# A hybrid decoder step: the state space groups written out, a group's norm spread over three projections, the chunk's triangle as an fp32r product ahead of the turns

## The edit

- The loop over groups 1 to 7 is written out on TensorE, VectorE, ScalarE and POOL (SP's stays).
- The previous group's norm is spread: the norm of third j is done in projection j (j = 0, 1, 2). TensorE takes its mean after the projection's *second* third, VectorE does reciprocal and products there, before the last `raw_in`, and the low part after the convolution.
- POOL adds the two halves of `vsq` (`vadd`), so the mean is one product where it was two.
- In looped groups four of the eight weight subtractions move from POOL to VectorE (`low`), one behind each convolution.
- `s1` makes the decay matrix ahead of the turns, and the triangle and the identity are fp32r in place of bf16. `pe.wait_ge(w_ready)` and `bt_ready` move behind it, with the turns.

```diff
-        cut = sb("cut", [P, L], BF16)
-        cut_s = sb("cut_s", [NS, NS], BF16)
+        cut = sb("cut", [P, L], F32R)
+        cut_s = sb("cut_s", [NS, NS], F32R)
...
 # TensorE, proj
                         dense(c, j % 2, FULL, xhi, xlo, c)
-                        if j == 0 and n_vsum:
-                            vsum(g - 1, c)
+                        if n_vsum and j < NC and c == 1:
+                            vsum(g - 1, j)
 # TensorE, s1
-                    if c == 0:
-                        pe.wait_ge(xs_ready, 4 * g + 4)
-                    else:
-                        pe.wait_ge(w_ready, n)
-                        pe.wait_ge(bt_ready, n)
-                    for j in range(3):
-                        turn(t_bank[0:L, j * P:(j + 1) * P], xs[:, j, t0:t0 + L])
-                    pe.matmul(t_bank[0:l, 3 * P:3 * P + l], xs[:, 2, t0:t0 + l], xs[:, 3, t0:t0 + l],
-                              start=True, stop=True).then_inc(s1_done, 1)
                     wait(pe, e_done, n)
...
-                    pe.matmul(bc_bank[0:l, 0:HG * l], identb[0:l, 0:l], ctm, start=True, stop=False)
+                    pe.matmul(bc_bank[0:l, 0:HG * l], identr[0:l, 0:l], ctm, start=True, stop=False)
...
                     mm.then_inc(bc_done, 1)
+                    if c == 0:
+                        pe.wait_ge(xs_ready, 4 * g + 4)
+                    else:
+                        pe.wait_ge(w_ready, n)
+                        pe.wait_ge(bt_ready, n)
...
 # TensorE, vsum
-                pe.wait_ge(v_sq, 3 * g + c + 1)
+                pe.wait_ge(v_add, 3 * g + c + 1)
...
-                for j in range(2):
-                    mm = pe.matmul(m_bank[:, 0:TC], mean_w[:], vsq[:, j, :], start=j == 0, stop=j == 1)
-                mm.then_inc(v_sum, 1)
+                pe.matmul(m_bank[:, 0:TC], mean_w[:], vsq[:, 0, :], start=True, stop=True).then_inc(v_sum, 1)
...
-            with pe.Fori(1, NG) as g:
+            for g in range(1, NG):
                 group(g, False)
...
 # ScalarE, group
+                if not first:
+                    vnorm_a(g - 1, 0)
                 for j in range(4):
...
+                    if not first:
+                        if j > 0:
+                            silu(g, j - 1)
+                        if j < NC:
+                            vnorm_b(g - 1, j)
+                            vnorm_c(g - 1, j)
                     split(u + j + 2, j % 2, xa + 3 * j + 3)
-                    if j > 0:
+                    if first and j > 0:
                         silu(g, j - 1)
...
 # VectorE
+            def low(u, slot):
+                dve.wait_ge(w_hi, u + 1)
+                dve.wait_ge(w_lo, u + 2)
+                dve.tensor_tensor(wlo[:, slot, :], stage[:, slot, :], whi[:, slot, :].bitcast(F32), ALU.subtract)\
+                    .then_inc(w_lo, 1)
...
                         raw_in(g, j, c, first)
-                        if not first and j == 0:
-                            vnorm(g - 1, c)
+                        if not first and j < NC and c == 1:
+                            vnorm(g - 1, j)
...
                     dve.nop().then_inc(r_conv, 1)
+                    if not first:
+                        low(U_SSD + 8 * g + j, j % 2)
+                        if j < NC:
+                            vnorm_lo(g - 1, j)
...
 # POOL, group
+                    if not first:
+                        if j == 0:
+                            vadd(g - 1, 0)
+                        if j < 2:
+                            vadd(g - 1, j + 1)
                     pool.wait_ge(r_kept, 12 * g + 3 * j + 3)
...
-                    split(u + j + 2, j % 2)
+                    if first:
+                        split(u + j + 2, j % 2)
...
+            def vadd(g, c):
+                pool.wait_ge(v_sq, 3 * g + c + 1)
+                pool.tensor_tensor(vsq[:, 0, :], vsq[:, 0, :], vsq[:, 1, :], ALU.add).then_inc(v_add, 1)
```

More of the change, by code:

```diff
@@ L335, in hybrid_step @@
         s3_done, yg_ready, v_ready = sem("s3_done"), sem("yg_ready"), sem("v_ready")
+        v_add = sem("v_add")
         v_sq, v_sum, v_root, v_inv, v_norm, v_hi, v_lo = (sem(x) for x in (
@@ L1008, in s1 @@
                     mm.then_inc(bc_done, 1)
+                    if c == 0:
[3 more added lines that the diff above has]
+                        pe.wait_ge(bt_ready, n)
+                    for j in range(3):
+                        turn(t_bank[0:L, j * P:(j + 1) * P], xs[:, j, t0:t0 + L])
+                    pe.matmul(t_bank[0:l, 3 * P:3 * P + l], xs[:, 2, t0:t0 + l], xs[:, 3, t0:t0 + l],
+                              start=True, stop=True).then_inc(s1_done, 1)
                 def s2(c):
@@ L1436, in group @@
                 xa = A_SSD if first else A_SSD + 42 * g - 24
+                if not first:
+                    vnorm_a(g - 1, 0)
                 for j in range(4):
-                    for c in range(NC):
-                        if j == 0 and not first:
-                            if c == 0:
-                                vnorm_a(g - 1, 0)
-                            vnorm_b(g - 1, c)
-                        if j == 0 and not first:
-                            vnorm_c(g - 1, c)
+                    if not first:
[4 more added lines that the diff above has]
+                            vnorm_c(g - 1, j)
                     split(u + j + 2, j % 2, xa + 3 * j + 3)
-                    if j > 0:
+                    if first and j > 0:
                         silu(g, j - 1)
@@ L1530, in _ @@
             group(0, True)
-            with act.Fori(1, NG) as g:
+            for g in range(1, NG):
                 group(g, False)
@@ L2010, in _ @@
             group(0, True)
-            with dve.Fori(1, NG) as g:
+            for g in range(1, NG):
                 group(g, False)
@@ L2015, in _ @@
                 vnorm(NG - 1, c)
+                vnorm_lo(NG - 1, c)
                 if c:
@@ L2048, in _ @@
                                     pattern=[[1, L]], channel_multiplier=-1))
-            step(pool.memset(cut[:], 0.0))
-            step(pool.affine_select(out=cut[:], in_=cut[:], compare_op=ALU.is_ge, fill=NEG, base=0,
+            step(pool.memset(cut[:].bitcast(F32), 0.0))
+            step(pool.affine_select(out=cut[:], in_=cut[:].bitcast(F32), compare_op=ALU.is_ge, fill=NEG, base=0,
                                     pattern=[[1, L]], channel_multiplier=-1))
@@ L2273, in _ @@
             group(0, True)
-            with pool.Fori(1, NG) as g:
+            for g in range(1, NG):
                 group(g, False)
             phase_end(pool, 1)
+            for c in range(NC):
+                vadd(NG - 1, c)
             ffn(N_FFN1, U_FFN1)
```

18 lines of the change are left out of this document (10 added, 8 removed).

## The program it belongs to

```python
xbc = silu(causal_dwconv(concat([conv_hist, xbc]), conv_w, conv_b))      # width 4
acs = jnp.cumsum(dt * A, axis=2)
diff = acs[:, :, :, None] - acs[:, :, None, :]
decay = jnp.exp(jnp.where(causal, diff, -jnp.inf))
cb = jnp.einsum('bclgn,bcsgn->bclsg', Cm, Bm)
w = cb[..., None] * decay * dt[:, :, None]
y_diag = jnp.einsum('bclsgr,bcsgrp->bclgrp', w, x)
...
v = y * jax.nn.silu(z)
v = v.reshape(bt, L, N_GROUPS, D_INNER // N_GROUPS)
v = v * lax.rsqrt(jnp.mean(v * v, axis=-1, keepdims=True) + EPS)
out = (v.reshape(bt, L, D_INNER) * norm_g) @ w_out
```

## Where the time went without the edit

| | |
|---|---|
| three runs, median (lowest to highest) | 3433.74 us (3428.95 to 3435.48) |
| the profiled execution, its own time | 3429.95 us |
| its span in the trace | 3428.2 us |
| mean granted TensorE clock | 0.977 of full |
| VectorE, ScalarE, POOL busy | 45%, 25%, 30% of the span |
| mixer, from group 1's first product to group 7's last | about 1432 to 2526 us |

### One profiled run, no edit

How to read it: one execution, slowest core, us unless ns; L and a number is a source line. 1 busy time by engine, 2 the same in 40 slices (tenths; PEclk the granted TensorE clock), 3 DMA queues, 4 the chain that set the end, 5 groups by cost and what they waited for, 6 DMA issues and landing times.

```text
span 3428.2 us, 51155 instructions
## 1 busy us (share of the span) xinstructions
PE 3282.0 (96%) x19217; PEld 3098.3 (90%) x19217; DVE 1548.6 (45%) x2692; ACT 866.5 (25%) x1546; POOL 1036.8 (30%) x895
## 2 busy tenths in 40 slices
PE   7999999999999988899999999999979999999998
PEld 7994999999999977788888889898869999999997
DVE  3007253332223376557575756556566333222334
ACT  4226131111111122322323233222223111111112
POOL 5124252322223232233323232323324222222320
PEclk9999999999999998899999999999989999999999
DMA  3110111111111111020111111110201111111111
GB/s 118 37 37 18 37 44 46 46 43 43 43 43 43 43 31 44 21 63 23 55 40 38 46 32 46 46 51 27 63 15 38 47 45 43 43 43 43 43 43 59
DMA packets 224671, 147.95 MB, mean 43 GB/s; under 512 B 6658, under 2 KB 206434, under 8 KB 224480
## 3 DMA queue, kind: packets, MB, share of 16 engines
q1 hardware_dynamic: 224344, 145.90, 14.4%
q10 hardware_dynamic: 176, 0.02, 0.0%
HBM read 131.18 MB, written 15.44 MB: 43 GB/s over the span
## 4 chain that ended last, share of the span: by engine, by line
PE 83%; DVE 8%; issue 3%; ACT 2%; DMA 2%; POOL 1%; DVEq 0%; POOLq 0%; ACTq 0%; SPq 0%
PE bank L606 69%; PE bank L597 3%; DVE arena L1814 2%; PE bank L1016 2%; PE bank L1021 1%; PE bank L1022 1%; PE bank L1053 1%; PE bank L1059 1%; DMA arena<-in_state_ssm 1%; PE bank L1001 1%; DVE arena L1657 1%; DVE arena L1818 1%; PE bank L755 1%; DMA out_ss_s<-arena 1%; PE bank L765 1%
## 5 line engine op out<-in xcount | busy, mean ns | idle before, releaser
L606 PE MATMUL bank<-xhi,whi 128*128 128x368 f32 x3840 | 1298.0, 338 | 56.7 <-DVE arena L1943 30.6
L606 PE MATMUL bank<-xlo,whi 128*128 128x368 f32 x3840 | 1284.2, 334 | 0.0
L606 PE MATMUL bank<-xhi,wlo 128*128 128x368 f32 x3840 | 1280.7, 334 | 0.0
L2071 POOL TENSOR_TENSOR wlo<-stage,whi 128x1024 fp32r<-128x1024 f32 x220 | 538.5, 2448 | 1464.1 <-ACT whi L1172 1464.0
L606 PEld LDWEIGHTS bank<-xhi,whi 128*128 128x128 f32 x3840 | 735.5, 192 | 73.6 <-issue 31.8
L606 PEld LDWEIGHTS bank<-xlo,whi 128*128 128x128 f32 x3840 | 734.6, 191 | 3.4 <-issue 0.3
L606 PEld LDWEIGHTS bank<-xhi,wlo 128*128 128x128 f32 x3840 | 734.1, 191 | 0.0
L606 PE MATMUL bank<-ahi,whi 128*128 128x368 f32 x1440 | 494.7, 344 | 10.5 <-DVE h L1928 6.2
L606 PE MATMUL bank<-alo,whi 128*128 128x368 f32 x1440 | 477.1, 331 | 0.0
L606 PE MATMUL bank<-ahi,wlo 128*128 128x368 f32 x1440 | 476.8, 331 | 0.0
L1172 ACT ACTIVATE whi<-stage 128x1024 fp32r<-128x1024 f32 x220 | 231.3, 1051 | 807.0 <-PE bank L606 807.0
(11 more groups left out here) (221 smaller groups left out, 2908.8 us busy)
## 6 DMA issues: line engine op xcount, KB each, us to landing
stage<-in_ssd_w_in SPq DMA_DIRECT2D x48, 512.0 KB, 4.1
stage<-in_ffn_w_gate SPq DMA_DIRECT2D x44, 512.0 KB, 3.8
stage<-in_ffn_w_up SPq DMA_DIRECT2D x44, 512.0 KB, 3.8
stage<-in_ffn_w_down SPq DMA_DIRECT2D x44, 512.0 KB, 3.6
stage<-in_cf_w_pw SPq DMA_DIRECT2D x24, 512.0 KB, 3.9
arena<-in_state_ssm SPq DMA_DIRECT2D x16, 512.0 KB, 4.7
out_ss_s<-arena SPq DMA_DIRECT2D x16, 512.0 KB, 3.2
stage<-in_ssd_w_out SPq DMA_DIRECT2D x16, 512.0 KB, 3.6
```

The source lines that it names most:

```text
L606: mm = pe.matmul(bank[b][:, 0:TC], w[:, slot, w0:w0 + P], x[:, k, cs], start=n == 0, stop=n == 3 * len(offs) - 1)
L2071: pool.tensor_tensor(wlo[:, slot, :], stage[:, slot, :], whi[:, slot, :].bitcast(F32), ALU.subtract)\
```

## Measured

The edit saved 2.3% of the run time.

The kernel before took 3433.32 us (median of 4 runs, 3428.95 to 3435.48), the changed one 3353.77 us (4 runs, 3347.98 to 3357.14). The ratio is 0.9768, with a 95% interval of 0.9755 to 0.978: 80 us or 2.3% less. The forecast was 3348 us. The changed kernel's profiled execution took 3356.73 us, its span is 3354.9 us and its mean granted clock 0.984 of full (0.977 before).

A forecast was written before the change was run, and what follows sets the result against it. TensorE, busy 96% of the span, was taken as the bound. Terms 27.2+17.9+13.0+19.6+4.6+3.0 = 85.3 us off the profiled 3429.95 give 3344.6, or 3348 us as a median; range 3331 to 3382.

The forecast's parts named there:

- wait for `raw_in` and its clock: Ahead of projection 2 in seven looped groups: TensorE's wait goes, 27.2 us, and the half clock behind it, 17.9 us.
- half of the mean: Norm's mean in the looped groups: POOL's `vadd` halves its passes, 0.62 us for each of 3x7, 13.0 us.
- groups written out: At the loop's turn: six "issue" waits go, 12.8 us, and four half-clock stretches behind them, 6.8 us; together 19.6 us.
- order in the chunk: Chunk 2 of each looped group: turns no longer wait for L1973, 0.66 us times 7, 4.6 us.
- fp32r for bf16: Triangle product of 80 chunks: taken as zero, bounds -8 to +14 us.
- subtractions to VectorE: Four weight subtractions a looped group: 1.3 us of VectorE's time in a projection, counted in its sum, no separate gain.
- group 0: Waits between chunks in group 0, already written out: 0.6 us each of four, 0.5 at its sample chunk; 3 us (0 to 8).
- tail: After the last group: two exposed sums halve and one `vadd` comes in, counted as zero.
- POOL's hold: Fourth projection's convolution: VectorE stands still during POOL's weight subtraction, 2.14 us of the convolution's 7.50 us.
- VectorE's sum: VectorE's work in each of projections 0 to 2: 13.2 us, against TensorE's 12.7 us.
- the first rival: VectorE becomes the bound of the projections: one 2.1 us wait a group and 2.7 of clock, 3382 us; chance 13%.
- Table loads: ScalarE alternates Sqrt with Silu, each load 1.28 us: room before the root is needed, so zero cost.

The follow-up runs named there:

- The looped variant: The changed kernel with groups 1 to 7 as hardware loops again on the four engines: 3363.97 us.
- turns first: The changed kernel with the turns ahead of triangle and row product again, fp32r kept: 3367.21 us.
- order-only kernel: The kernel before with only the triangle (still bf16) and row product put ahead of the chunk's turns: 3421.54 us.

## Looking back

### Why the prediction came out right

The steps that the forecast rests on hold: the waits named went, the half clock in the looped groups went with them, and what was counted as covered by other engines stayed covered. By its own steps, on the looped groups (the terms of the sum for them are 82.3 us; 79.1 and 80.2 were measured):

| term | predicted | measured |
|---|---|---|
| wait for `raw_in` and its clock | 27.2 + 17.9 = 45.1 | 43.0 more when the norm is put back (47.5 less the 4.5 of that edit's own) |
| half of the mean | 13.0 | 11.5 to 12.6 more when put back; 0.62 a mean in the rows |
| groups written out | 19.6 | 12.4 when undone last, 24.6 when done alone |
| order in the chunk | 4.6 | 8.4 undone, 5.0 of it without one stretch at half clock; 7.7 alone, mostly clock |
| fp32r for bf16 | 0 (-8 to +14) | 1.5 to 2.6 lost |
| subtractions to VectorE | 0, and a condition of the first | 14 when undone |
| group 0 | 3.0 | 0.5 to 1.7 |
| tail | 0 | +4.7 or -2.8, by the run |

- **What made the wait** was named rightly: the norm in projection 0, with POOL's hold a second burden. Its price was right to some 2 us. VectorE's sum was 13.2 us a projection, 12.7 were measured: the convolution 5.3 for 5.4, the subtraction 1.23 for 1.3. `raw_in` runs 8.3 us into the projection where I had 9.4 to 10.1. Both errors are on the safe side, and the first rival needed them to be on the other. VectorE has 0.4 us of idle time a projection and its `raw_in` 4.4 us of cushion; with the subtractions on POOL it falls 1.9 us behind in each of three projections, and the wait does come.
- **Written out** was mis-sized where I counted the clock: I gave each of four stretches to the wait of 2.1 us just ahead of it. The 12.8 us of the wait itself, 0.2 more than its two parts 11.6 and 1.0, came out: from a group's last row product to the next group's first product, over the six turns, the edit gives 13.2 us alone and 12.1 last. The looped variant has six such waits and one stretch. Waits of 3.8 us in `raw_in`'s place had half clock behind them in every group, waits of 2.0 us (subtractions on POOL) in one of seven, and one wait of 0.86 us (turns first) had it too. And in the kernel before, this edit alone and the order alone took away 10.2 and 13.6 us of half clock behind waits for `raw_in` that hardly changed. So a stretch can't be booked to the wait just ahead of it; what decides where it falls stays open. The sum for all stretches together, 17.9+6.8=24.7 us, is near half of the 57.7 us of half clock that went (28.9).
- **The edits undone one at a time** cost the looped groups 47.5+14.1+12.4+11.5+8.4=93.9 us, where together they gave 79 to 80. They need not agree. 4.5 of the 93.9 are an edit's own. The 14.1 of the subtractions are a wait for `raw_in` that comes only because the norm is spread, so they belong to the first term and are no gain beside it. The other four make 75.3, and what is missing to 79 to 80 can be the half clock that comes back only when several stalls stand together: 57.7 us went in all, and putting the edits back singly brings back 34.2, 3.4 and 4.4.
- **Order in the chunk** was right in its mechanism, the wait at chunk 2, and near in its size (5.0 us for 4.6). The waits for L1996 in the looped groups fell too, from 4.7 to 3.8 us in the order-only kernel. The rest of the 7.7 and 8.4 is clock.
- **The triangle's type**: I took the chunk's product and found nothing to lose. The sample group's, 64 rows by 256 columns, takes twice its time in fp32r; it is small enough that the sum hardly moves.
- **Group 0** lost about the idle time predicted, 2.1 to 2.9 us for 3 (33.5 to 31.4 and 30.6), but it spends more at half clock, 41.0 and 45.8 us for 39.3, and gives 0.5 to 1.7 us. The kernel before's own half clock there is 39.3 us in one profile and 58.5 in the written-out one with the same code, so this term is within what varies by itself.
- **Table loads** cost nothing, as said. ScalarE, same projection:

```profile
2178.85 1.13 ACT L1512 ACTIVATE arena<-arena 128x1104 f32<-128x1104 f32 x1 [2.75 <-DVEq L1887]
2180.00 1.28 ACT L1425 ACT_TABLE_LOAD   x1
2181.51 0.57 ACT L1425 ACTIVATE arena<-bank,eps 128x368 f32<-128x368 f32 x1 [0.22 <-PE bank L1133]
```

The load starts 0.02 us behind the activation and the root waits for TensorE's mean, not for the table. The Trainium skill, "ScalarE: Activation LUTs", "What ACT_TABLE_LOAD costs", has the same 1.28 for the load and adds a drain of 1.38 at each switch; the trace has no room for that drain: all 84 loads of this kernel start 0.02 us behind the activation ahead of them or later, and the soonest activation behind one starts 0.01 us after it.
- **The tail** was put at zero. Four of the changed kernel's eight runs lie in the upper heap, and the 7 us wait of the one profiled is most of what the median lies over 3348. That the median came within 6 us of the forecast is in part luck: looped groups that gave 2 to 3 us less than the sum, group 0 1 to 3 less, and a tail that takes up to 5 more or gives 3.

### What to carry to other kernels

Put a serial piece of work of a helping engine where each step has slack, in pieces of the size of the slack, and sum that engine's work per step against the bound's before doing so: here 12.7 against 12.7 fits and 14.6 does not. When waits and a lower clock go together, count the clock once for all of them, and do not book a stretch to the wait just ahead of it; test by undoing the edits one at a time and doing one alone, and expect the two to differ. Once the waits of the steady part are gone, look at the parts that were written out by hand already.

### What the hardware showed beside that

- A turn of a loop costs TensorE 1.9 us of idle on the average of six, and 2.6 in the order-only kernel (15.7 us in 6), which the order does not explain. The groups written out show nothing of the kind.
- An fp32r product of 64 rows by 256 columns ahead of fp32 products takes 0.256 to 0.260 us to the next start, a bf16 one in its place 0.133. At 104 rows by 416 columns, ahead of an fp32r product, they take 0.279 and 0.269. Which of the differences between the two places decides, no run shows.
- A start-to-start time is to be read with the one before it: behind the fp32 product the fp32r triangle has 0.031 and 0.344 us, the bf16 one 0.092 and 0.270.
- VectorE's fold of 368 columns took 0.54 us in one run and 2.56 in another, by what POOL did beside it, and with it the wait of TensorE was 7.0 or 0.9 us and the tail 909.6 or 902.1.
